# Masks added during the row maxima, heads normed undivided, attention fillers reordered, nine low halves on GpSimd

### What is the reference?

```python
h = rmsnorm(x, g_mix)
(nq, nkc, nvc, nks, nvs, nkw, nvw, ngt, mq, mk, mv, mo, mi, mf) = split_cols(h @ w_in, IN_SIZES)
# attention: 8 heads of 64 in 2 key groups; three masked softmaxes a head
# (compressed blocks, selected blocks, window), each weighed by a gate
o_nsa = nsa_mixer(nq, nkc, nvc, nks, nvs, nkw, nvw, sigmoid(ngt), ...)
# mLSTM: 4 heads of 128
h_m = num / max(abs(den), exp(-m_t))
mixed = concat([head_rmsnorm(o_nsa), sigmoid(mo) * head_rmsnorm(h_m)])
x = x + mixed @ w_out
hq, hm = rmsnorm(x, g_mem_q), rmsnorm(mem, g_mem_kv)
q, k, v = hq @ w_mem_q, hm @ w_mem_k, hm @ w_mem_v       # 4 heads of 256, 256 memory rows
x = x + (softmax(q k' / 16) v) @ w_mem_o
a, b = split(causal_dwconv(rmsnorm(x, g_ffn) @ w_up), 2)   # 3 taps, 2816 columns each
x = x + (gelu(a) * b) @ w_down
return rmsnorm(x, g_final)
```

### What was edited?

The mask constants change sign, the queries are scaled by a negative factor, and one VectorE instruction (tensor_tensor_reduce) adds the mask to the scores in PSUM and takes the minimum; the matmuls with the identity go, and the exponential is taken with scale -1. The mLSTM heads are normed without the division by the denominator: the squared denominator times eps is added to the squares. The head sum comes after one query pair, both query pairs before vs and vw, and the transposes of vs and vw become items of the attention list, which is now written out; the second to fourth memory-key fillers can be issued in halves, the first quarter of the memory values in four pieces, and the mLSTM half of the first two w_out pairs ahead of the attention's norm. GpSimd makes the low halves of nine tiles (mem_k 3 to 7, mem_v 0 to 3) and adds the squares of the two norms in pairs, so that each norm takes four matmuls and not eight. The decays and compressed blocks come after the first mk tile.

```diff
-           + [("vs", 0), ("vw", 0)] + [("q", m) for m in range(4)] + [("mem_k", m) for m in range(KT)]
+           + [("q", 0), ("q", 1), ("vs", 0), ("q", 2), ("q", 3), ("vw", 0)] + [("mem_k", m) for m in range(KT)]
...
+def pool_makes(n):
+    return W_AT["mem_k", 2] < n <= W_AT["mem_v", 3]
...
+ATTENTION = [
+    ("S", HALO_ITEM, 0), ("S", 0, 0), ("W", 2, 0), ("TVS", 0, 0), ("S", 1, 0), ("F", 0, 0), ("W", 3, 0), ("S", 2, 0),
+    ("TVW", 0, 0), ("F", 1, 1), ("TH", 0, 0), ("S", 3, 0), ("F", 1, 2), ("W", 4, 0), ("S", 4, 0), ("VH", 0, 0),
+    ("W", 5, 0), ("E", 0, 0), ("W", 6, 0), ("S", 5, 0), ("T", 0, 0), ("F", 2, 0), ("T", 0, 1), ("V", 0, 0),
+    ("W", 7, 0), ("T", 0, 2), ("S", 6, 0), ("V", 0, 1), ("F", 3, 1), ("T", 0, 3), ("V", 0, 2), ("T", 0, 4),
+    ("W", 8, 0), ("W", 9, 0), ("S", 7, 0), ("V", 0, 3), ("T", 0, 5), ("V", 0, 4), ("E", 0, 0), ("F", 3, 2),
+    ("T", 0, 6), ("M", 4, 0), ("V", 0, 5), ("T", 1, 0), ("M", 3, 1), ("V", 0, 6), ("T", 1, 1), ("M", 3, 2),
+    ("V", 1, 0), ("W", 10, 0), ("T", 1, 2), ("V", 1, 1), ("T", 1, 3), ("M", 2, 3), ("V", 1, 2), ("W", 11, 0),
+    ("T", 1, 4), ("V", 1, 3), ("M", 2, 4), ("T", 1, 5), ("V", 1, 4), ("T", 1, 6), ("M", 2, 5), ("V", 1, 5),
+    ("X", 0, 0), ("V", 1, 6)]
+LAST_PIECE = 5
+
...
-        return np.where(np.concatenate([past, near[:, WIN0:], done], axis=1), 0.0, NEG).astype(np.float32)
+        return np.where(np.concatenate([past, near[:, WIN0:], done], axis=1), 0.0, -NEG).astype(np.float32)
...
-            def heads_and_queries():
-
-                s = open_slot("head_sum", 0)
-                pe.wait_ge(*S.next("heads_squared"))
-                for b in range(2):
-                    ins = mm(ps[:, s, b, 0:2 * NQ], ones[:, :], hd[:, 2 * b:2 * b + 2, :].rearrange("p h t -> p (h t)"),
-                             start=True, stop=True)
-                full("head_sum", ins)
-                for i in range(2):
-                    query_pair("q", i, own_tokens, NQ, slot=2 - 2 * i)
-
...
-            token_tile(("vs", 0), slot=1)
-            heads_and_queries()
-            token_tile(("vw", 0), WIN0, slot=3)
-            s = open_slot("vs_turn", 1)
...
+            query_pair("q", 0, own_tokens, NQ, slot=2)
+            s = open_slot("head_sum", 0)
+            pe.wait_ge(*S.next("heads_squared", 3))
+            for b in range(2):
+                ins = mm(ps[:, s, b, 0:2 * NQ], ones[:, :], hd[:, 2 * b:2 * b + 2, :].rearrange("p h t -> p (h t)"),
+                         start=True, stop=True)
+            full("head_sum", ins)
+            query_pair("q", 1, own_tokens, NQ, slot=1)
+            token_tile(("vs", 0), slot=3)
...
-                return mm(o, ident_r[0:rows, 0:rows], mask[0:rows, m0:m0 + n], start=False, stop=True)
...
+            def out_half(i, j, ks):
+
+                w = whole_tile(("w_out", 2 * i + j))
+                for k in ks:
+                    ins = mm(ps[:, JOB["w_out", "pair", i][0], j, 0:NQ], w[:, k * P:k * P + P], mix[:, k, :], start=k == MH,
+                             stop=k == MH - 1)
+                return ins
+
...
-                    if k % 2 == 0:
-                        pe.wait_ge(*S.next("squared"))
-                    ins = mm(ps[:, s, 0, 0:NQ], ones[:, :], sq[:, k, :], start=k == 0, stop=k == KT - 1)
+                for k in range(0, KT, 2):
+                    pe.wait_ge(*S.next("sq_paired"))
+                    ins = mm(ps[:, s, 0, 0:NQ], ones[:, :], sq[:, k, :], start=k == 0, stop=k == KT - 2)
...
-                pool.wait_ge(*S.at(loaded, 16))
-                pool.tensor_tensor(mask[:, :], plain[:, :], ones[0:rows, 0:1].to_broadcast([rows, KEYS]),
-                                   ALU.mult).then_inc(*S.up("masks_ready"))
+            for n in range(N_W):
+                if pool_makes(n):
+                    weights_low(pool, n)
+            for n in range(2):
+                for k in range(0, KT, 2):
+                    pool.wait_ge(*S.next("squared"))
+                    pool.tensor_tensor(sq[:, k, :], sq[:, k, :], sq[:, k + 1, :], ALU.add).then_inc(*S.up("sq_paired"))
...
-            act.wait_ge(*S.next("heads_made"))
-            f(hd[:, :, :], hv[:, :, :], ACT.Square).then_inc(*S.up("heads_squared"))
+            s = take(act, "num")
+            f(hv[:, :, :].rearrange("p (b h) t -> p b (h t)", b=2), ps[:, s, :, 0:2 * NQ], ACT.Square).then_inc(*S.up("heads_squared"))
+            act.wait_ge(*emptied("den"))
+            f(hd[:, :, :], hd[:, :, :], ACT.Square, scale=math.sqrt(EPS)).then_inc(*S.up("heads_squared"))
             s = take(act, "head_sum")
-            f(hd[:, :, :].rearrange("p (b h) t -> p b (h t)", b=2), ps[:, s, :, 0:2 * NQ], ACT.Sqrt, scale=1.0 / MDH,
-              bias=EPS).then_inc(*S.up("heads_rooted"))
+            f(hd[:, :, :].rearrange("p (b h) t -> p b (h t)", b=2), ps[:, s, :, 0:2 * NQ], ACT.Sqrt,
+              scale=1.0 / MDH).then_inc(*S.up("heads_rooted"))
+            ahead(W_AT["vw", 0] + 1)
             act.wait_ge(*S.at("mix_made", 1))
...
-            dve.wait_ge(*emptied("den"))
-            chained(dve.reciprocal(hd[:, :, :], hd[:, :, :]))
+            dve.wait_ge(*S.at("heads_squared", 2))
+            tt(hd[:, :, :], hd[:, :, :], hv[:, :, :], ALU.add).then_inc(*S.up("heads_squared"))
             s = take(dve, "num")
-            tt(pairs(hv), ps[:, s, :, 0:2 * NQ], pairs(hd), ALU.mult).then_inc(*freed("num"))
+            dve.wait_ge(*S.next("mo_done"))
+            tt(pairs(o_gate), ps[:, s, :, 0:2 * NQ], pairs(o_gate), ALU.mult).then_inc(*freed("num"))
...
+                def negated(o, m, branch):
+                    return dve.tensor_tensor_reduce(o, o, m, 1.0, 3e38, ALU.add, ALU.min, shift[0:e, item, branch:branch + 1])
...
-                chained(dve.tensor_reduce(part2[0:e, item, :], ps[0:e, s, :, 0:half], AX.X, ALU.max, negate=True))
-                dve.tensor_reduce(shift[0:e, item, 0:1], ps[0:e, s, 1, half:half + CMP], AX.X, ALU.max, negate=True)
-                tt(shift[0:e, item, 2:3], part2[0:e, item, 0:1], part2[0:e, item, 1:2], ALU.min).then_inc(*S.up("shifted"))
+                negated(ps[0:e, s, :, 0:half], mask[0:e, SEQ + skip:SEQ + WIN].rearrange("p (c n) -> p c n", c=2), 2)
+                negated(ps[0:e, s, 1, half:half + CMP], mask[0:e, SEQ + WIN:KEYS], 0).then_inc(*S.up("shifted"))
```

More of the change, by code:

```diff
@@ L682, in _, with memory_keys @@
             x_roots()
-            def memory_keys(i):
+            def memory_keys(i, part):
                 o = ps[:, 3, min(i, 1), :].rearrange("p (j m) -> p j m", j=2)
-                if i > 1:
-                    pe.wait_ge(*S.at("keys_kept", i))
-                for j in range(2):
+                for j in range(2) if not part else (part - 1,):
+                    if i > 1 and j == 0:
+                        pe.wait_ge(*S.at("keys_kept", i))
                     w = tile_of(("mem_k", 2 * i + j))
@@ L695, in memory_keys, with memory_values @@
                         tile_done(("mem_k", 2 * i), ins)
-                ins.then_inc(*S.up("keys_filled"))
-                TILE_DONE[W_AT["mem_k", 2 * i + 1]] = S.made("keys_filled")
-            def memory_values(i):
+                    else:
+                        ins.then_inc(*S.up("keys_filled"))
+                        TILE_DONE[W_AT["mem_k", 2 * i + 1]] = S.made("keys_filled")
+            def memory_values(i, units=range(2 * KT), slot=None):
                 job = ("mem_v", "quarter", i)
-                s = open_slot(job)
-                for j in range(MEMT):
+                if units[0] == 0:
+                    open_slot(job, slot)
+                s = JOB[job][0]
+                for k, j in [divmod(u, MEMT) for u in units]:
                     t = slice(j * P, j * P + P)
[L705 to L714, removed]
+                    ws, o = slice(k % 4 * 2 * P, k % 4 * 2 * P + 2 * P), ps[:, s, j, 0:2 * P]
+                    hi, lo = tile_of(("mem_v", 2 * i + k // 4))
+                    mm(o, hm[:, 0, k, t], hi[:, ws], start=k == 0, stop=False)
+                    mm(o, hm[:, 0, k, t], lo[:, ws], start=False, stop=False)
+                    ins = mm(o, hm[:, 1, k, t], hi[:, ws], start=False, stop=k == KT - 1)
+                    if k == KT // 2 - 1 and j == MEMT - 1:
+                        tile_done(("mem_v", 2 * i), ins)
+                if units[-1] == 2 * KT - 1:
+                    full(job, ins)
+                    job_done(("mem_v", 2 * i + 1), job)
             first_values((3, 2))
@@ L753, in _ @@
             full("gate_turns", ins)
[L755 to L769, removed]
             def turn_keys(head):
@@ L793, in states, with decays_and_blocks @@
                 full(job, ins)
+            def decays_and_blocks():
+                for i in range(2):
+                    job = ("decay", i)
+                    s = open_slot(job)
+                    for j in range(2):
+                        ins = mm(ps[:, s, j, 0:3 * NQ], ident[0:MH, 2 * i + j:2 * i + j + 1].to_broadcast([MH, P]),
```

(142 more changed lines are left out.)

164 lines of the change are left out of this document (58 added, 106 removed).

### What did one profiled run look like?

How to read it: one execution, slowest core, us unless ns; L and a number is a source line. 1 busy time by engine, 2 the same in 40 slices (tenths; PEclk the granted TensorE clock), 3 DMA queues, 4 the chain that set the end, 5 groups by cost and what they waited for, 6 DMA issues and landing times.

```text
span 535.6 us, 8279 instructions; the slowest of 8 cores (528.6 to 535.6 us)
## 1 busy us (share of the span) xinstructions
PE 504.0 (94%) x3462; PEld 456.2 (85%) x3462; DVE 313.2 (58%) x546; ACT 200.4 (37%) x338; POOL 7.5 (1%) x10
## 2 busy tenths in 40 slices
PE   5999999999999999959998878899999999999995
PEld 4789999978888898929897776899889999999994
DVE  2958647225887536375859826414321577777775
ACT  4933231283634121065546534303041333332333
POOL 0000000000000000400000000000000000000000
PEclk9799999979999999979889999899999999999999
DMA  8941050543111110633112141797906989999911
GB/s 224 321 174 43 2 158 1 183 135 115 39 40 39 43 38 0 169 117 106 39 40 80 40 124 73 232 309 258 295 8 184 318 248 299 326 322 317 315 69 39
DMA packets 22804, 78.81 MB, mean 147 GB/s; under 512 B 2460, under 2 KB 3804, under 8 KB 22636
## 3 DMA queue, kind: packets, MB, share of 16 engines
q1 hardware_dynamic: 22624, 78.04, 46.3%
q10 hardware_dynamic: 144, 0.26, 0.1%
HBM read 77.76 MB, written 0.52 MB: 146 GB/s over the span
## 4 chain that ended last, share of the span: by engine, by line
PE 84%; DVE 8%; DMA 3%; ACT 3%; issue 1%; SPq 1%; DVEq 0%; ACTq 0%
PE ps L586 25%; PE ps L559 8%; PE ps L560 8%; PE ps L561 8%; DMA raw<-in_w_tiles 3%; PE ps L858 3%; PE ps L600 3%; PE ps L601 3%; PE ps L602 3%; DVE split L502 2%; DVE pt_lo L1488 2%; PE ps L1053 2%; PE ps L1054 2%; PE ps L1055 2%; PE ps L910 1%; PE ps L709 1%
## 5 line engine op out<-in xcount | busy, mean ns | idle before, releaser
L586 PEld LDWEIGHTS ps<-xg,raw 128*128 128x128 f32 x832 | 96.1, 190 | 1.5
L586 PE MATMUL ps<-xg,raw 128*128 128x130 f32 x832 | 96.7, 275 | 0.0
L502 DVE TENSOR_TENSOR split<-raw,split 128x1024 fp32r<-128x1024 f32 (+1 forms) x51 | 61.8, 1219 | 31.9 <-ACT split L1150 31.9
L559 PE MATMUL ps<-h,split 128*128 128x512 f32 (+1 forms) x160 | 62.8, 392 | 5.3 <-DVE split L502 3.6
L1150 ACT ACTIVATE split<-raw 128x1024 fp32r<-128x1024 f32 (+2 forms) x53 | 54.3, 1032 | 26.8 <-DMA raw<-in_w_tiles 25.4
L560 PE MATMUL ps<-h,split 128*128 128x512 f32 (+1 forms) x160 | 62.1, 388 | 0.0
L561 PE MATMUL ps<-h,split 128*128 128x512 f32 (+1 forms) x160 | 62.1, 388 | 0.0
L559 PEld LDWEIGHTS ps<-h,split 128*128 128x128 f32 x160 | 31.4, 196 | 12.0 <-DVE split L502 4.1
L600 PE MATMUL ps<-split,h 128*128 128x264 f32 (+1 forms) x128 | 36.5, 285 | 0.0
L601 PE MATMUL ps<-split,h 128*128 128x264 f32 (+1 forms) x128 | 36.1, 282 | 0.0
L602 PE MATMUL ps<-split,h 128*128 128x264 f32 (+1 forms) x128 | 36.1, 282 | 0.0
(11 more groups left out here) (324 smaller groups left out, 933.3 us busy)
## 6 DMA issues: line engine op xcount, KB each, us to landing
raw<-in_w_tiles SPq DMA_DIRECT2D x129, 512.0 KB, 6.0
x_f<-in_x_rows SPq DMA_DIRECT2D x7, 512.0 KB, 11.5
raw<-in_w_tiles SPq DMA_DIRECT2D x2, 528.0 KB, 15.8
w<-in_cmp_first SPq DMA_DIRECT2D x1, 1024.0 KB, 16.7
mem_f<-in_mem_rows SPq DMA_DIRECT2D x1, 1024.0 KB, 8.2
mask_own_in<-in_mask_own SPq DMA_DIRECT2D x1, 880.0 KB, 6.2
raw<-in_w_tiles SPq DMA_DIRECT2D x2, 256.0 KB, 5.5
x_f<-in_x_rows SPq DMA_DIRECT2D x2, 256.0 KB, 5.1
```

What stands on the lines that cost most here:

```text
L502: eng.tensor_tensor(split[s][:, 1, 0:c], raw[r][:, 0:c], split[s][:, 0, 0:c].bitcast(FP32), ALU.subtract).then_inc(sems[f"w_low{s}"], 1)
L559: mm(o, w[0][:, ks], x[0], start=first, stop=False)
L586: ins = mm(ps[:, s, j, 0:n], w[:, k * P:k * P + P], x(k), start=k == ks[0], stop=k == ks[-1])
```

### What were the times without the change?

| what | value |
|---|---|
| time, median of 2 runs | 540.47 us (539.45 to 541.49) |
| time of the profiled execution | 537.64 us |
| its span, slowest core | 535.6 us (cores 528.6 to 535.6) |
| PE busy | 504.0 us (94%) |
| DVE busy | 313.2 us (58%) |
| ACT busy | 200.4 us (37%) |
| POOL busy | 7.5 us (1%) |
| chain that ended last | PE 84%, DVE 8%, DMA 3%, ACT 3% |

### Did it help?

Run time went down by 5.3%.

The kernel after takes 510.61 us (median of 9 runs), the kernel before 539.5 us over 8 runs beside it: the ratio is 0.947, with a 95% interval of 0.945 to 0.948. That is 28.9 us less; 20 us were forecast. In the profiled executions the slowest core's span falls from 535.6 to 508.0 us, 27.6 us.

The account below looks back on a forecast made before the run. TensorE, busy 94% of the span, was taken to set the pace; 6 + 8 + 4 + 1 + 1.8 = 20.8, say 20 us, off 540.5 gave 520.5 us, range 511 to 533.

Parts of the forecast that it names:

- The stall before the first scores: From 212 to 236 us TensorE idles 6.9 us, queries waiting behind the head norm; the earlier head sum was to gain 6 us.
- The masks off TensorE: 36 mask matmuls of 0.25 us, more at the lower clock of 236 to 280 us, leave TensorE: 8 us.
- The feared doubling of that instruction: Fused add and maximum takes twice 1.22 us, some 20 us more on VectorE, ending at 545 us; slower by over 2%: 0.05.
- The step that failed: From 280 to 334 us TensorE idles 8.2 us; VectorE's relief and smaller filler pieces should bring back half, 4 us.
- VectorE's relief: Nine low halves of 1.22 us, 11 us, go from VectorE to GpSimd, helping TensorE's idle from 280 to 334 us.
- The tail: The w_out half done ahead was to fill about 1 us of the tail.
- The two norm sums in half as many matmuls: Halving both norm sums, 1.79 us each, was to save 1.8 us.

### Why was the prediction right in its direction and too small?

The kernel went from 539.5 to 510.6 us, 28.9 us less; 20 us less and 511 to 533 us were forecast. The time lies 0.4 us below that range; 1.0 us of the distance to the forecast 520.5 us is the kernel before, taken as 540.5 and measured as 539.5 us.

**The main cause is the order of the attention list,** the largest single one, though less than half of the gain. The new list puts products of the memory weights between the short and the waiting items. With the old list alone put back into the new kernel the time was 524.1 us, 13.5 us more than 510.6. With the masks alone put back on TensorE it was 517.75 us (7.1 more), with the nine low halves back on VectorE 513.2 us (2.6 more), with the old order of vs, head norm, queries and vw 519.6 us (9.0 more, of which a part is a wait that this edit made itself). The four add up to 32.2 us and the whole gain is 28.9 us, so they overlap. In the old list TensorE was idle for 10.1 us of the attention stretch and, on the slowest core, lost some 8.9 us to a lower clock; with the new one 2.7 and 1.7 us. The undivided head norm, the halved norm sums, the half of w_out done ahead and the later decays were not undone one at a time.

**The stall before the first scores, forecast 6 us: right in size.** TensorE's idle time there fell from 6.9 to 0.6 us. The stretch is 8.5 us shorter (41.3 to 32.8), and 2.3 us of that is less busy time: the value transposes, which took 2.2 us there, part of it at a clock of 0.50, and moved into the attention.

The forecast put the stall on the head norm and its reciprocal of 3.41 us. That reciprocal is still there in the new kernel (3.40 us, at 208.29 us). The one that went was another, 3.40 us at 203.18 us of the kernel before, which ran beside the vs products. What followed the norm was longer: SyncE issued the masks and the next weights only when mix was ready, and VectorE, in whose program the low half of the next tile stands ahead of those of the queries, sat idle for 9.3 us until that tile had come. These are the chain of the kernel before and VectorE's row in its timeline:

```profile
216.63 0.71 DVE mix L1720
217.36 0.33 SPq L1123
217.73 0.42 SPq L1124
218.20 8.57 DMA raw<-in_w_tiles
226.84 1.07 ACT split L1150
```

```profile
227.93 1.23 DVE L502 TENSOR_TENSOR split<-raw,split 128x1024 fp32r<-128x1024 f32 x1 [9.34 <-ACT split L1150]
```

With the old order alone put back, the head norm still undivided, the stretch was 41.2 us long with 7.0 us idle. So the undivided norm alone did not remove the stall, and the new order was needed; whether the order would do it with the division kept was not run.

**The masks off TensorE, forecast 8 us: near, by two slips that cancel.** Putting them back cost 7.1 us. The forecast's own terms, 36 matmuls at 0.25 us or more, make 9 us or more and not 8; the 36 took 7.2 us in the attention stretch, 0.20 us each. VectorE paid next to nothing: the add with its minimum over 128x1024 took 1.23 us with a read of the accumulator of 0.14 us behind it, the plain maximum 1.22 us. VectorE was busy for 64.0 us of the attention stretch with the plain maxima and 64.3 us with the fused ones. The feared doubling of that instruction did not come.

**The step that failed: the new list was put at 4 us, as half of the 8.2 us that TensorE was idle between 280 and 334 us, and a better clock at nothing.** This took the gain of the new list, and of VectorE's relief, from one idle sum of one window. The whole attention stretch, from the first halo scores to the last value sum, held 8.9 us of idle time, of which 6.1 went, not 4. More important, the sum had no term for the clock, though it named the lower clock of 236 to 280 us for the masks. Over the whole span the clock rose from 0.970 to 0.985, worth some 8.5 us on the slowest core (estimated as 0.030 x 535.6 - 0.015 x 508.0), which is about what the forecast fell short by. Averaged over the eight cores it rose from 0.976 to 0.987, some 6 us. The idle time gained was forecast as 6 + 4 + 1 = 11 us and came to 10.9, but that is luck: 6.2 and 6.1 us in the first two places, 1.8 at the tail, and 3.3 us lost before them. In the attention stretch of the kernel before, TensorE was busy for all of 263 to 272 us at a granted 0.62 of full speed, 0.38 x 9 = 3.4 us lost; after, only 260 to 266 us ran low, at 0.72, and 0.28 x 6 = 1.7 us were lost. These are the lines, of the kernel before and then of the kernel after:

```profile
263.00:272.00 9.00, 9.00 (x36) 7.99 (x37) 5.93 (x15) 4.40 (x11) 0.00 (x0) 0.62 0.17 58
```

```profile
260.00:266.00 6.00, 6.00 (x33) 5.60 (x34) 5.91 (x9) 2.14 (x4) 4.57 (x2) 0.72 0.40 134
```

The terms of the old sum do not add freely either. The kernel with only the old list put back had no mask matmuls and GpSimd's help, and its slowest core still took 98.6 us for the attention, against 99.1 us in the kernel before, with the mask matmuls and without the help. It held the value transposes too, some 1.8 us, and some 0.9 us of w_out, but most of the work saved came back: 1.2 us more idle time, and 12 us at a clock of 0.50, which cost 6 us. Its other cores took 93.5 to 96.1 us, against 98.4 to 100.6 us before, so there part of the saving stayed. On the core that sets the time, hardly any of the masks' gain would have been seen without the new order; that is read from these two traces, and no run undid both.

**Of the list's 13.5 us**, 7.5 us came back when the second and fourth memory-key fillers were left whole (518.1 us), 2.8 us of it as idle time and 3.7 us as clock, and 1.8 us when the memory values were left in one piece (512.4 us). The values' pieces do little. If the parts add up, which was not tested, the other 4.2 us belong to where the scores, turns and whole fillers stand: with the old list TensorE waited 1.6 us for the first value sum of each group and 1.9 us before scores, in slots that turns still held. That rest was not taken apart.

**The tail, forecast 1 us: 4.1 us.** Between the last value sum and the first norm sum the idle time fell from 2.0 to 0.1 us, and the clock rose from 0.94 to 1.00, 0.06 x 30.4 = 1.8 us; about 0.9 us is work of w_out done ahead, in the attention. The size was off, by the clock again. Why the clock was low there before was not taken apart.

**The two norm sums in half as many matmuls, forecast 1.8 us: right by the trace.** The stretch from the first of them to the end is 1.9 us shorter, and its idle time is 6.8 us in both.

**Not foreseen: a loss of 2.4 us before all this.** The part up to the mLSTM numerators, where decays and compressed blocks moved behind the first mk tile, is 196.6 us long against 194.2, with TensorE idle for 10.4 us against 7.2. From 100 to 197 us the trace of the kernel before has one wait of TensorE, 0.9 us; the kernel after has these:

```profile
PE ps L550 <- DVE k_norm L1635: 1.3, 1, 1.3
PE ps L798 <- DVE mem_sq L1692: 1.2, 1, 1.2
PE ps L815 <- DVE dec L1661: 0.9, 1, 0.9
PE ps L550 <- DVE split L493: 0.5, 1, 0.5
```

Every core reaches this point later than before, by 0.9 to 4.0 us. But the cores of one kernel also differ there, by 3.8 us before, and the move was not undone alone, so its price stays open. By stretches the account is -2.4 + 8.5 + 15.5 + 4.1 + 1.9 = 27.6 us, the difference of the two spans.

### What carries over to other kernels?

Where one engine is busy 94% of the time, read its granted clock beside its idle time: here the low clock sat in windows that looked fully busy, and a forecast from busy and idle sums alone came out 9 us short. Work taken off the engine that sets the pace counts in full only if what is left is ordered so that it neither waits nor loses the clock; keep divisible fillers for the places around small items, and test the order by putting the old one back and then part by part, since pieces that look important may be worth little. And before crediting an engine's relief, measure what the helper takes from it: nine low halves moved off VectorE were 11 us of its work and 2.6 us of time.

### What did the runs show of the hardware?

**TensorE's clock was low while the engine was counted as busy.** In the new kernel with only the old attention list put back it was granted 0.50 of full speed, 1.2 of 2.4 GHz, from 251 to 263 us with 12.00 of 12.00 us busy. Just before it came a halo turn (14 transposes of 16x16, 247.4 to 248.4 us), a wait of 1.0 us, and scores; the window itself holds 30 matmuls of only 32 columns for the halo rows' value sums (251.9 to 259.0 us) and more scores. In the kernel after, the same sums ran at full clock from 256.2 to 260.1 us, with 24 matmuls of a key filler of 256 columns ahead of the scores before them, and the clock was low only in the 6 us from 260 us on, 0.72 on average. In the Trainium skill, the page "TensorE: Matmul & The Clock Gate", section "What's actually happening", says that the gate knows two states, 1.2 and 2.4 GHz, and follows how busy the engine has been. The two levels agree with this trace. The busy share of the same window does not tell the clock, since it was 100% at 0.50; these traces do not show whether the narrow matmuls, the wait before them or both brought it down.

**GpSimd held VectorE up.** The timeline of the kernel after, VectorE's rows and then GpSimd's (start us, us, engine, line, operation):

```profile
259.04 1.38 DVE L1820 TENSOR_SCALAR probs<-probs,coef 128x1024 f32<-128x1024 f32 x3
...
260.99 5.63 DVE L1820 TENSOR_SCALAR probs<-probs,coef 128x1024 f32<-128x1024 f32 x3
```

```profile
261.43 5.13 POOL L493 TENSOR_TENSOR split<-raw,split 128x1024 fp32r<-128x1024 f32 x2 [2.45 <-ACT split L1171]
```

The same three multiplications took 1.38 us and then 5.63 us, and ended together with GpSimd's two subtractions (261.43 + 5.13 = 266.56 us). On average the multiplication took 693 ns, and 517 ns in the kernel with the low halves on VectorE. The Trainium skill, page "GPSIMD Engine Reference", section "1. Specifications", says that GpSimd shares its SBUF interfaces with VectorE and that they contend where VectorE's instruction is in a two-port mode or has two SBUF inputs. The trace agrees that they contend; it does not show the mode of this multiplication. The masked minimum, which reads PSUM and SBUF, showed no such stretch: over 128x640 it took 0.86 us at 256.92 us, inside a GpSimd subtraction (256.63 to 258.99 us), and 0.86 us at 267.68 us, outside one. Its mean was 784 ns, and 783 ns in the kernel with the low halves on VectorE.

**A low half costs GpSimd twice VectorE's time**, 2.43 us against 1.22 us for 128x1024. The same page, section "4.1 Engine selection", puts GpSimd at about half VectorE's speed for two-input elementwise work, and the trace agrees.
